# Half of the queries on the own rows first, in pieces; keys and values after them, with the halo rows last

## The edit

The four units of the first half of the queries go first, on the own rows, and the two units of keys and values follow, in the tile order own, own, halo. What is stored stays where it is; only the order of reading changes (`PAIRS_FIRST`). The first two slabs of queries are computed in pieces: high x high, high x remainder of the weights, remainder of the rows x high, each with its own wait. They need only the first half of the columns of x (`transpose_h(n, 0)`). `g_pre` and the identity are loaded from ScalarE's queue and no longer from SyncE's. Rotations of the first queries come ahead of those of the keys.

```diff
-KV, Q, CONV, ZA, GATES, YAB, Y, UNITS = 0, 2, 10, 42, 50, 66, 82, 90
 SLABS = KT // 2
+KV, CONV, ZA, GATES, YAB, Y, UNITS = 4, 10, 42, 50, 66, 82, 90
+Q = [0, 6]
+KV_LAST = KV + 1
+PAIRS_FIRST = [1, 2, 0]
+TILE_ORDER = [1, 2, 0]
...
-USE_KV, USE_Q = 0, TILES
-USE_CONV = USE_Q + 2 * TT
+USE_KV = TT
+USE_Q = [0, USE_KV + TILES]
+USE_CONV = USE_Q[1] + TT
...
+                stored = PAIRS_FIRST[pair] if pair < len(PAIRS_FIRST) else pair
+                sp.dma_start(w_raw[:, pair % RAW_PAIRS, :, :], weights[stored].rearrange("p (a n) -> p a n", a=2))\
...
-            load_x(0)
-            sp.dma_start(gpre_cols[:, :], g_pre).then_inc(gpre_loaded, 16)
-            sp.dma_start(ident[:, :], masks[:, 0:P]).then_inc(ident_loaded, 16)
-            for unit in range(KV, Q):
-                sp.dma_start(w_raw[:, 0, unit, :], weights[0, :, unit * COLS:(unit + 1) * COLS])\
-                    .then_inc(kv_loaded[unit], 16)
-                load_x(unit + 1)
+            for unit in range(2):
+                load_x(TILE_ORDER[unit])
+                sp.dma_start(w_raw[:, 0, unit, :], weights[PAIRS_FIRST[0], :, unit * COLS:(unit + 1) * COLS])\
+                    .then_inc(first_loaded[unit], 16)
             load_pair(1)
+            load_x(TILE_ORDER[2])
+            load_pair(2)
...
+            def first_slab_high(unit, t):
+
+                hi, lo = parts(unit, 2)
+                pe.wait_ge(w_hi_ready, unit + 1)
+                pe.wait_ge(h_hi_ready, TT * t + 1)
+                for a in range(2):
+                    nc.tensor.matmul(bank(USE_Q[0] + t), h_hi[:, 2 * unit + a, own_cols(t)], hi[:, a, :],
+                                     start=unit == 0 and a == 0, stop=False)
+
+            def first_slab_low_weights(unit, t):
+                hi, lo = parts(unit, 2)
+                wait_weights(unit)
+                for a in range(2):
+                    nc.tensor.matmul(bank(USE_Q[0] + t), h_hi[:, 2 * unit + a, own_cols(t)], lo[:, a, :],
+                                     start=False, stop=False)
+
+            def first_slab_low_rows(unit, t):
+                hi, lo = parts(unit, 2)
+                pe.wait_ge(h_ready, TT * t + 1)
+                for a in range(2):
+                    ins = nc.tensor.matmul(bank(USE_Q[0] + t), h_lo[:, 2 * unit + a, own_cols(t)], hi[:, a, :],
+                                           start=False, stop=False)
+                if t == TT - 1:
+                    ins.then_inc(unit_done, 1)
...
+            def kv_tile(n):
+
+                t = TILE_ORDER[n]
+                dst = bank(USE_KV + n)[:, 0:2 * KVH * HD]
+                if n == 0:
+
+                    pe.wait_ge(x_normed, TT * TILES)
+                else:
+                    wait_bank(USE_KV + n)
+                pe.wait_ge(h_ready, TT * (n + 1))
+                for unit in (KV, KV_LAST):
+                    wait_weights(unit)
+                    hi, lo = parts(unit, SLABS)
                     for a in range(SLABS):
-                        kt = SLABS * unit + a
-                        nc.tensor.matmul(dst, left[:, kt, token_cols(t)], hi[:, a, :],
-                                         start=left is h_hi and kt == 0, stop=False)
-                if t == 0:
-                    wait_weights(unit)
-                for a in range(SLABS):
-                    kt = SLABS * unit + a
-                    ins = nc.tensor.matmul(dst, h_hi[:, kt, token_cols(t)], lo[:, a, :],
-                                           start=False, stop=kt == KT - 1)
-                if unit == Q - 1:
-                    ins.then_inc(kv_ready, 1)
-                elif t == TILES - 1:
-                    ins.then_inc(unit_done, 1)
+                        kt = SLABS * (unit - KV) + a
+                        for m, (left, w) in enumerate(((h_lo, hi), (h_hi, lo), (h_hi, hi))):
+                            ins = nc.tensor.matmul(dst, left[:, kt, token_cols(t)], w[:, a, :],
+                                                   start=kt == 0 and m == 0, stop=kt == KT - 1 and m == 2)
+                    if unit == KV_LAST:
+                        ins.then_inc(kv_ready, 1)
+                    elif n == TILES - 1:
+                        ins.then_inc(unit_done, 1)
...
-            warm_up(7)
+            warm_up(6)
             spread_gain()
-            warm_up(3)
-            for half in range(2):
-                transpose_h(0, half)
-            for t in range(TILES):
-                kv_tile(t, 0)
-                if t + 1 < TILES:
+            warm_up(4)
+            transpose_h(0, 0)
+            warm_up(1)
+            first_slab_high(0, 0)
+            first_slab_low_weights(0, 0)
+            first_slab_low_rows(0, 0)
+            transpose_h(0, 1)
+            first_slab_high(1, 0)
+            first_slab_low_rows(1, 0)
+            transpose_h(1, 0)
+            first_slab_low_weights(1, 0)
+            for unit in range(2):
+                first_slab_high(unit, 1)
+                first_slab_low_weights(unit, 1)
+            for unit in range(2):
+                first_slab_low_rows(unit, 1)
+            transpose_h(1, 1)
+            for s in range(2, SLABS):
+                for t in range(TT):
+                    pe.wait_ge(h_ready, TT * (t + 1))
+                    wait_weights(s)
+                    ins = slab(s, s, t, bank(USE_Q[0] + t), h_hi, h_lo, own_cols(t))
+                ins.then_inc(unit_done, 1)
+            for n in range(TILES):
+                kv_tile(n)
+                if n == 0:
                     for half in range(2):
-                        transpose_h(t + 1, half)
-                kv_tile(t, 1)
-            for unit in range(Q, CONV):
-                half, s = divmod(unit - Q, SLABS)
-                slab_unit(unit, s, USE_Q + TT * half, h_hi, h_lo, own_cols)
-                if unit == Q + 2:
+                        transpose_h(2, half)
+            for s in range(SLABS):
+                slab_unit(Q[1] + s, s, USE_Q[1], h_hi, h_lo, own_cols)
+                if s < TT:
+                    transpose_q(s)
...
-            input_squares(0)
+            act.dma_start(gpre_cols[:, :], g_pre).then_inc(gpre_loaded, 16)
+            act.dma_start(ident[:, :], masks[:, 0:P]).then_inc(ident_loaded, 16)
+            input_squares(TILE_ORDER[0])
             weights_hi(0)
-            input_squares(1)
             input_hi(0, 0)
+            input_squares(TILE_ORDER[1])
+            weights_hi(1)
             input_hi(0, 1)
-            weights_hi(1)
-            input_squares(2)
             input_hi(1, 0)
+            weights_hi(2)
             input_hi(1, 1)
-            weights_hi(2)
-            input_hi(2, 0)
-            input_hi(2, 1)
-            for unit in range(3, BUFS):
+            weights_hi(3)
+            input_squares(TILE_ORDER[2])
+            for unit in (KV, KV_LAST):
                 weights_hi(unit)
-            for t in range(TILES):
-                v_hi(t)
-            weights_hi(BUFS)
-            for now in range(Q, UNITS):
+            for half in range(2):
+                input_hi(2, half)
+            for n in range(TILES):
+                weights_hi(Q[1] + n)
+                v_hi(n)
+            weights_hi(Q[1] + TILES)
+            for now in range(Q[1], UNITS):
 
 
                 last = now - 1
-                if now in (CONV - 1, CONV):
-                    q_hi(now - CONV + 1)
-                if now in (CONV + 3, CONV + 4):
-                    q_hi(TT + now - CONV - 3)
+                if now in (Q[1] + 1, Q[1] + 2):
+                    q_hi(now - Q[1] - 1)
...
-                input_norm(t)
-                for half in range(2):
-                    input_lo(t, half)
-                weights_lo(t)
+            input_norm(0, 0)
+            weights_lo(0)
+            input_lo(0, 0)
+            input_norm(0, 1)
+            input_norm(1, 0)
+            weights_lo(1)
+            input_lo(0, 1)
+            input_lo(1, 0)
+            input_norm(1, 1)
+            weights_lo(2)
+            input_lo(1, 1)
+            for unit in range(3, Q[1]):
+                weights_lo(unit)
+            for half in range(2):
+                input_norm(2, half)
+            for half in range(2):
+                input_lo(2, half)
             dve.wait_ge(consts_loaded, N_CONSTS)
-            for t in range(TILES):
-                k_and_v(t)
-                if t < TT:
-                    weights_lo(TILES + t)
-            for now in range(Q, UNITS):
+            rotate_q(0)
+            weights_lo(Q[1])
+            rotate_q(1)
+            k_and_v(0)
+            weights_lo(Q[1] + 1)
+            k_and_v(1)
+            weights_lo(Q[1] + 2)
+            k_and_v(2)
+            for now in range(Q[1], UNITS):
 
                 last = now - 1
-                if now in (CONV - 1, CONV):
-                    q_lo(now - CONV + 1)
-                if now in (CONV + 3, CONV + 4):
-                    q_lo(TT + now - CONV - 3)
```

(197 more changed lines are left out.)

7 lines of the change are left out of this document (removed).

## What the kernel has to compute

```python
h = rmsnorm(x, g_pre)
xc, bg, cg, zc, q, k, v, za, ga, gb = split(h @ w_in)
ya = (silu(zc) * bg * causal_conv3(cg * xc)) @ w_proj_conv
q, k = rope(q), rope(k)
yb = (silu(za) * window_attention(q, k, v, sinks)) @ w_proj_attn   # window 128, 16 heads of 64, 2 key heads
y = (sigmoid(ga) * ya + sigmoid(gb) * yb) @ w_out
return x + rmsnorm(y, g_post)
```

## Baseline

| what | value |
|---|---|
| time, median of 3 runs | 310.71 us (310.28 to 310.86) |
| the profiled execution: time / span of its slowest core | 310.66 us / 308.8 us |
| spans of the 8 cores | 305.0 to 308.8 us |
| busy: TensorE (PE) / its weight loads (PEld) | 295.2 us (96%) / 267.3 us (87%) |
| busy: VectorE (DVE) / ScalarE (ACT) / GpSimd (POOL) | 213.3 us (69%) / 174.0 us (56%) / 4.4 us (1%) |
| chain that ended last: PE / DVE / DMA / ACT | 83% / 8% / 3% / 2% of the span |

### One profiled run, no edit

The page is one execution under the profiler, slowest core; times in us unless marked ns, Lnnn a source line. Parts: engine busy times, 40 slices in busy tenths (PEclk is TensorE's granted clock), DMA queues, the critical chain, the costliest instruction groups (busy, mean ns, idle before and its releaser), DMA issues.

```text
span 308.8 us, 4710 instructions; the slowest of 8 cores (305.0 to 308.8 us)
## 1 busy us (share of the span) xinstructions
PE 295.2 (96%) x1845; PEld 267.3 (87%) x1845; DVE 213.3 (69%) x367; ACT 174.0 (56%) x299; POOL 4.4 (1%) x18
## 2 busy tenths in 40 slices
PE   7589999989999999999999999999999999999992
PEld 5389887989999999999999999888888888888881
DVE  1466969899958768696969498985544557556615
ACT  3625464548757677777777777685454334433420
POOL 1000000000000000000000000000000000000001
PEclk9959999999999999999999999999999999999999
DMA  6953665543635343444334363564645465463003
GB/s 159 355 199 125 191 231 181 214 139 107 202 137 213 126 171 138 139 136 138 136 138 154 136 249 134 158 252 166 255 146 239 160 206 202 136 206 136 0 2 136
DMA packets 8661, 51.31 MB, mean 166 GB/s; under 512 B 1344, under 2 KB 1600, under 8 KB 3008
## 3 DMA queue, kind: packets, MB, share of 16 engines
q1 hardware_dynamic: 8640, 51.02, 46.9%
HBM read 49.96 MB, written 1.05 MB: 165 GB/s over the span
## 4 chain that ended last, share of the span: by engine, by line
PE 83%; DVE 8%; DMA 3%; ACT 2%; issue 2%; SPq 1%; DVEq 0%; POOLq 0%; POOL 0%; ACTq 0%
PE ring_ps L308 33%; PE ring_ps L318 31%; PE side_ps L318 7%; DVE w_lo L730 3%; DMA x_rows<-x 3%; PE side_ps L426 2%; PE side_ps L412 2%; PE side_ps L401 2%; PE ring_ps L369 2%; PE ring_ps L363 1%; DVE att L727 1%; DVE qu L730 1%; PE side_ps L350 1%; DVE h_lo L730 1%; ACT kk L528 1%
## 5 line engine op out<-in xcount | busy, mean ns | idle before, releaser
L730 DVE TENSOR_TENSOR w_lo<-w_raw,w_hi 128x1024 fp32r<-128x1024 f32 x90 | 109.2, 1220 | 28.7 <-ACT w_hi L528 28.3
L528 ACT ACTIVATE w_hi<-w_raw 128x1024 fp32r<-128x1024 f32 x90 | 94.0, 1056 | 55.3 <-PE ring_ps L318 44.4
L308 PE MATMUL ring_ps<-h_hi,w_lo 128*128 128x256 f32 (+1 forms) x320 | 91.1, 285 | 0.0
L308 PE MATMUL ring_ps<-h_hi,w_hi 128*128 128x256 f32 (+1 forms) x320 | 90.3, 282 | 0.0
L308 PE MATMUL ring_ps<-h_lo,w_hi 128*128 128x256 f32 (+1 forms) x320 | 90.3, 282 | 0.0
L308 PEld LDWEIGHTS ring_ps<-h_lo,w_hi 128*128 128x128 f32 x320 | 60.8, 190 | 0.3
L308 PEld LDWEIGHTS ring_ps<-h_hi,w_lo 128*128 128x128 f32 x320 | 60.8, 190 | 0.3
L308 PEld LDWEIGHTS ring_ps<-h_hi,w_hi 128*128 128x128 f32 x320 | 60.8, 190 | 0.0
L318 PE MATMUL ring_ps<-w_hi,h_lo 128*128 128x512 f32 x96 | 37.5, 391 | 0.0
L318 PE MATMUL ring_ps<-w_lo,h_hi 128*128 128x512 f32 x96 | 37.4, 389 | 0.0
L318 PE MATMUL ring_ps<-w_hi,h_hi 128*128 128x512 f32 x96 | 37.4, 389 | 0.0
(11 more groups left out here) (111 smaller groups left out, 389.3 us busy)
## 6 DMA issues: line engine op xcount, KB each, us to landing
w_raw<-weights SPq DMA_DIRECT2D x44, 1024.0 KB, 4.8
w_raw<-weights SPq DMA_DIRECT2D x2, 512.0 KB, 8.7
x_rows<-x SPq DMA_DIRECT2D x2, 512.0 KB, 9.6
out<-zc SPq DMA_DIRECT2D x4, 256.0 KB, 2.2
zc<-x SPq DMA_DIRECT2D x1, 512.0 KB, 3.4
prob<-g_post SPq DMA_DIRECT2D x1, 512.0 KB, 6.1
mask<-masks SPq DMA_DIRECT2D x1, 384.0 KB, 10.4
rope<-tables SPq DMA_DIRECT2D x1, 192.0 KB, 10.1
```

Of the source, the lines that this page charges most:

```text
L308: ins = nc.tensor.matmul(dst, w[:, kt, :], moving[:, kt, cols], start=kt == 0 and n == 0, stop=kt == KT - 1 and n == 2)
L528: return nc.scalar.activation(dst, src, ACT.Copy)
L730: return nc.vector.tensor_tensor(dst, a, b, ALU.subtract)
```

## Measured

Run time went up by 2.8%.

The kernel takes 319.05 us (median of 4 runs) where the kernel before takes 310.5 us in the same session: 1.0277 times as long, with a 95% interval of 1.0260 to 1.0295. The medians in this text are of all runs; the ratios leave out runs in which one die had a lower clock.

The account below looks back on a forecast made before the run. The prediction took TensorE as the bound almost everywhere, held up in the first 30 us by what lands. A gain of 2.6 us plus 1 us for the clock, less 0.5 us for stalls, gave 307.6 us, range 305.2 to 310.0.

Parts of the forecast that it names:

- take off 0.5 us for stalls further on: After the head: 0.5 us deducted because VectorE has rotations of queries, keys and values and weight splits close together.
- 2.6 for the work done: In the head: by 24.3 us, 8.3 us of full-clock work done against 5.7, a gain of 2.6 us.
- 1 for the clock: In the head: denser TensorE work from 15.6 us may bring the clock back earlier, counted as 1 us.
- the way to the other side: Strongest losing case: first weights no earlier, clock low until 28 us, VectorE late for second half of queries; 311.9 us.
- 8.3 us of projection work: Head, by 24.3 us: 4.0 us of work until about 15.6 us, then 4.3 us at half clock.
- 4.0 us of work done by 15.6 us: Head: twelve 512-column matmuls and twelve transposes, 4.0 us at full clock, run in the gaps until about 15.6 us.
- TensorE at half clock from there to 24.3 us: Head: from 15.6 to 24.3 us TensorE runs densely at half clock, doing another 4.3 us of work.
- about 1 us earlier, 9 us: Start of the head: first weights, issued second and not fourth, about 1 us earlier, put at 9 us.
- dense projection work: Head: denser TensorE work from 15.6 us may restore the clock earlier; each microsecond of that gives 0.5 us.

## Review

### Why the prediction was wrong

I forecast 307.6 us, faster with a chance of 0.81, and the kernel took 319.05, 2.8% longer than before.

**The main cause.** TensorE waits twice for VectorE, with transposes of rotated queries: 2.0 us at 47.8 us and 3.2 us at 60.8 us, on the slowest core each followed by about 3.4 us at the lower clock (means of 0.62 and 0.53 in stretches of 2 us). Filling a hole of 4.3 us in VectorE's list, by rotating the first queries before the halo rows' remainders, brought the ratio from 1.0277 to 1.0143; putting the transposes of the second half of the queries back by two units brought it to 1.0148; both together to 1.0023 (1.0013 to 1.0033). That is 2.54 of the 2.77 points. With the identity's load back on SyncE's queue as well, it was 0.9976 (0.9964 to 0.9988); these three edits are the three repairs below.

**The step that failed** is the small deduction for what comes after the head: "take off 0.5 us for stalls further on". On the slowest cores 8.3 us arose there. That is 7.8 of the roughly 11.5 us between forecast and measurement; the other 3.7 us lie in the head, where I forecast a gain of 3.6 us (2.6 for the work done, 1 for the clock) and the second half of the queries started 0.1 us later. I saw that rotations of queries, keys and values and the weight remainders come close together on VectorE, but did not add them up against the new places of the transposes. The rows to do it were there. The kernel before has its query transposes just behind VectorE's rotations and already waits 1.2 us for them, with VectorE 89% busy from 50 to 60 us and 98% from 60 to 70. Its stretches (the third busy time is VectorE's):

```profile
50.00:60.00 10.00, 9.72 (x73) 8.96 (x72) 8.93 (x13) 6.40 (x9) 0.00 (x0) 1.00 0.48 149
60.00:70.00 10.00, 9.05 (x77) 8.88 (x76) 9.75 (x22) 4.61 (x8) 0.00 (x0) 1.00 0.47 170
```

The diff moves the second half's transposes two convolution units (5.8 us at 2.9 us each) earlier, without moving their rotation earlier in VectorE's list. It also puts the halo rows' remainders, whose transposes TensorE does only after the first tile of keys and values, ahead of rotations that were ready. An engine that works in order turns such a place into idling: 4.3 us. I named VectorE's lateness for the second half of the queries as part of the way to the other side, but gave it 311.9 us all told, and so priced neither the two waits nor the clock behind them.

**Where the estimate of the head stands.** By 24.3 us, when the kernel before had its clock back, I had 8.3 us of projection work (in us at full clock) against 5.7, a gain of 2.6 us. The change can be measured in the same way. With 0.228 us for each 512-column matmul and 11.3 us for keys and values, all that the first half of the queries and the keys and values need comes to 22.2 us at full clock. The change ended them at 41.16 us, after a wait of 1.34 us, so by 24.3 us it had done 22.2 - 15.5 = 6.7 us of it. With the two repairs for VectorE it was 7.8 (ended at 40.04 us; 6.5 in another execution of that kernel, which ended them at 41.36 us), with all three 8.0 (39.82 us), on the slowest core each time. So 6.5 to 8.0 is the spread, and not all of it comes from the repairs. That the 8.3 comes so near is in part luck, since two of its terms missed in opposite directions. I had 4.0 us of work done by 15.6 us, but the change started its first projection only at 15.9 us. And I had TensorE at half clock from there to 24.3 us, but it was at full clock from about 16 us on.

**Two terms were missing.** The identity: I gave the move of its load to ScalarE's queue no cost. It landed 9.4 us after its issue, against 3.9 before. With it back in its old queue as the only repair the ratio went from 1.0277 to 1.0233 (1.0200 to 1.0266), which is not clear of noise; on top of the two other repairs it was worth about 1.5 us (1.0023 to 0.9976). Both are much less than the 5 us by which it was late, since the first weights, copied from 10.6 us on, then held TensorE up for 3.3 us, and on five of the eight cores the clock then fell to half. And keys and values wait 1.34 us in every version of the change for VectorE to norm the halo rows, at 31 us in the change. The kernel before has no such wait; it takes half of the 2.6 us away.

**The first weights and the clock.** The first weights, issued second and not fourth, landed no earlier: ScalarE's copy of them began at 10.2 us in the change and at 10.0 before, so the step "about 1 us earlier, 9 us" failed. The clock did come back earlier, at about 16 us on the slowest core against 24.3 us before. But it was not dense projection work that came before the rise, as I had it: until 15.9 us TensorE had done only products of zeros (its warm-up) and transposes. The view of the granted clock reads 1.00 from the start here, and the durations don't bear that out. Four transposes took 1.05 us at 14.07 us, and four others 0.60 us at 17.57 us:

```profile
14.07 1.05 PE L357 MATMUL side_ps<-ident,gates 128*128 128x128 f32 x4
...
17.57 0.60 PE L357 MATMUL side_ps<-ident,gates 128*128 128x128 f32 x4
```

With the three repairs the kernel took 0.9976 (0.9964 to 0.9988) of the time before, so the new order is worth about 0.7 us, a quarter of the 2.6. The slowest core hides a part of it. In that kernel's profile three cores kept the full clock from their first projection on and started the second half of the queries at 36.9 to 37.0 us; on the other five the clock was at half until about 17 to 18.5 us, and they started it at 39.2 to 40.1 us.

### What to carry to other kernels

When a diff reorders the work of the busiest engine, write down for each engine that works in order what it must finish before each new wait, and when; a step put ahead of ready work in such a list costs as much as if it were work. A wait in a dense stretch of TensorE is to be priced with the slow clock behind it, here about 1.7 us on top of 2.0 and 3.2, even where it falls on some of the cores only, since the slowest core sets the time. And when a change loses much, repair its parts one at a time: a gain of 0.7 us was hidden under losses of about 9.3 us (3.0%) that the idea did not need.

### What the runs showed of the hardware

The 64 KB identity, issued at 1.2 us on ScalarE's queue while SyncE's queue had two row tiles and two weight units in flight, took 9.4 us to land; issued on SyncE's queue right behind the first rows it took 3.9 us in the kernel before, and 4.0 and 5.2 us in the two kernels with its load put back. Over all cores of all profiles it was 6.6 to 10.2 us on ScalarE's queue (40 cores) and 3.5 to 5.2 us on SyncE's (24 cores). The view of the loads issued from 0 to 14 us, of the kernel before and then of the kernel after (the last number is us from issue to landing):

```profile
ident<-masks SPq DMA_DIRECT2D x1, 64.0 KB, 3.9
```

```profile
ident<-masks ACTq DMA_DIRECT2D x1, 64.0 KB, 9.4
```

The Trainium skill's page "DMA: Bandwidth & Descriptors" (section "Issuing engines are not separate DMA queues") says that loads from different engines run on the same 16 DMA engines and interleave, and that issuing from several engines saves only the issuing time. The trace agrees in so far as packets of both queues ran side by side (682 and 288 of them from 0 to 14 us), and adds that a small load can lose by it: here 5.5 us. How the packets of the two queues took turns was not measured.

TensorE's clock fell after an idle time of only 2.0 us in the middle of dense work, but not on every core: on three of eight in the kernel after (on core 4 to 0.62 in the next 2 us, then 0.53, then 1.00), on one of eight with the later transposes, and on three of eight with the identity's load put back. After the idle time of 3.2 us it fell on all eight cores in each of the three kernels that have it, and after the one of 1.3 us at about 30 us it stayed at 1.00 on all eight in every version of the change.

The granted clock can read 1.00 in the first 16 us where TensorE runs at half: on core 4 of the kernel after it does, on core 5 it reads 0.53 and 0.61 for 8 to 12 and 12 to 16 us, and on both four matmuls of the warm-up, at 12.2 and 11.7 us, took 2.05 us.
